# Four products of constants on TensorE behind the last sum of a norm, in a transformer stack on one core

## What was changed

A new helper issues `n` full float32 products of the constant 128x128 identity and a constant 128x512 pattern into a PSUM bank. It is called with n = 4 at the end of `pe_tail` of the LayerNorm (four places in the program) and of the RMS norm that has a product behind it (one place). The bank is the one that held the shift, whose last reader is the step that increments `pre`; the LayerNorm waits for that first. Nothing reads what the four products write.

```diff
--- before.py
+++ after.py
@@ -772,6 +772,12 @@
         inv_root(act, core.line[INV2][:], core.psum[MEAN_BANK], self.inv, core.param("eps_rms"))
 
 
+def keep_busy(core, pe, bank, n):
+
+    for _ in range(n):
+        pe.matmul(core.psum[bank], core.const("ident"), core.const("chunk"), start=True, stop=True)
+
+
 class LayerNorm:
 
 
@@ -812,6 +818,8 @@
         pe.matmul(core.psum[MEAN_BANK], mean, core.Y[:, KD - 1, :], start=False, stop=True).then_inc(s.delta, 1)
         pe.wait_ge(s.sq, KD)
         pe.matmul(core.psum[SQUARE_BANK], mean, core.line[SQ1][:], start=False, stop=True).then_inc(s.e2, 1)
+        pe.wait_ge(s.pre, KD - 2)
+        keep_busy(core, pe, SHIFT_BANK, 4)
 
     def dve_block(self, dve, evac, b):
         core, s, Y = self.core, self.s, self.core.Y
@@ -930,6 +938,8 @@
         core, s = self.core, self.s
         pe.wait_ge(s.sq, KD)
         pe.matmul(core.psum[SQUARE_BANK], core.const("mean"), core.line[SQ1][:], start=False, stop=True).then_inc(s.e2, 1)
+        if self.late:
+            keep_busy(core, pe, SHIFT_BANK, 4)
 
     def dve_block(self, dve, evac, b):
         evac.dve(dve, self.core, b, self.b0 + b)
```

## The computation

```python
for layer in range(2):
    h = mixer(x)                     # rwkv + block attention, then a dilated mixer
    x = layer_norm(ALPHA * x + h, ln1_g[layer], ln1_b[layer])
    x = layer_norm(ALPHA * x + sq_relu_mlp(x, mlp_w1[layer], mlp_w2[layer]), ln2_g[layer], ln2_b[layer])

a = rms_norm(x, ln_mix_pre)
mix = four_mixers(a @ w_in) @ w_out
x = x + rms_norm(mix, ln_mix_post)
a = rms_norm(x, ln_ffn_pre)
x = x + rms_norm((silu(a @ w_gate) * (a @ w_up)) @ w_down, ln_ffn_post)
```

## Baseline

| what | value |
|---|---|
| median of 3 runs | 2278.15 us (2276.5 to 2279.51) |
| the profiled execution: its own time | 2282.55 us |
| the profiled execution: span of the trace | 2280.7 us |
| TensorE matmul busy | 2141.1 us (94%) |
| VectorE busy | 1236.6 us (54%) |
| ScalarE busy | 819.8 us (36%) |
| DMA queue 1 (weights) | 165.45 MB, 22.1% of 16 engines |

### Its profile

The page is one execution under the profiler, slowest core; times in us unless marked ns, Lnnn a source line. Parts: engine busy times, 40 slices in busy tenths (PEclk is TensorE's granted clock), DMA queues, the critical chain, the costliest instruction groups (busy, mean ns, idle before and its releaser), DMA issues. The chain is left out here.

```text
span 2280.7 us, 30049 instructions
## 1 busy us (share of the span) xinstructions
PE 2141.1 (94%) x12236; PEld 1703.5 (75%) x12236; DVE 1236.6 (54%) x1696; ACT 819.8 (36%) x1294; POOL 262.0 (11%) x268
## 2 busy tenths in 40 slices
PE   7899988999999989999989999999998989999996
PEld 6776876778887778888767888876665667878875
DVE  5547655642343566766563543467568536533544
ACT  3344323531232434444352322352224444322322
POOL 0000001000001100000201860022342010000002
PEclk9999998999999999999999999999998889999998
DMA  6210002222232222222122222223111032223321
GB/s 221 66 65 28 3 3 75 83 95 96 95 98 78 74 83 74 74 72 67 56 85 95 93 102 93 93 97 97 48 54 33 1 129 74 96 83 110 100 76 63
DMA packets 51512, 178.65 MB, mean 78 GB/s; under 512 B 5752, under 2 KB 5752, under 8 KB 51120
## 3 DMA queue, kind: packets, MB, share of 16 engines
q1 hardware_dynamic: 47712, 165.45, 22.1%
q10 hardware_dynamic: 3168, 7.60, 0.9%
q0 software_dynamic: 496, 3.69, 0.4%
HBM read 172.51 MB, written 4.21 MB: 77 GB/s over the span
## 5 line engine op out<-in xcount | busy, mean ns | idle before, releaser
L1104 DVE TENSOR_TENSOR w_lo<-w_raw,w_hi 128x1024 fp32r<-128x1024 f32 (+1 forms) x320 | 410.7, 1285 | 753.3 <-ACT w_hi L1097 753.1
L1202 PE MATMUL banks<-xh,w_hi 128*128 128x512 f32 x1560 | 627.2, 402 | 3.6 <-PEq L213 3.6
L1204 PE MATMUL banks<-xh,w_lo 128*128 128x512 f32 x1560 | 612.0, 392 | 0.0
L1203 PE MATMUL banks<-xl,w_hi 128*128 128x512 f32 x1560 | 611.5, 392 | 0.0
L1097 ACT ACTIVATE w_hi<-w_raw 128x1024 fp32r<-128x1024 f32 (+1 forms) x320 | 328.6, 1029 | 727.6 <-PE banks L1204 688.3
L1202 PEld LDWEIGHTS banks<-xh,w_hi 128*128 128x128 f32 x1560 | 295.8, 190 | 87.5 <-issue 21.2
L1204 PEld LDWEIGHTS banks<-xh,w_lo 128*128 128x128 f32 x1560 | 295.0, 189 | 63.7
L1203 PEld LDWEIGHTS banks<-xl,w_hi 128*128 128x128 f32 x1560 | 295.7, 190 | 59.0 <-issue 1.7
L1202 PE MATMUL banks<-hh,w_hi 128*128 128x512 f32 x688 | 271.4, 394 | 11.7 <-DVE w_lo L1104 4.8
L1204 PE MATMUL banks<-hh,w_lo 128*128 128x512 f32 x688 | 269.2, 391 | 0.0
L1203 PE MATMUL banks<-hl,w_hi 128*128 128x512 f32 x688 | 268.8, 391 | 0.0
(11 more groups left out here) (501 smaller groups left out, 2672.7 us busy)
## 6 DMA issues: line engine op xcount, KB each, us to landing
w_raw<-in_w SPq DMA_DIRECT2D x128, 512.0 KB, 3.3
w_raw<-in_w_gu SPq DMA_DIRECT2D x44, 512.0 KB, 3.3
w_raw<-in_w_c_in SPq DMA_DIRECT2D x40, 512.0 KB, 3.2
w_raw<-in_w_ab_in SPq DMA_DIRECT2D x27, 512.0 KB, 3.2
w_raw<-in_w_in SPq DMA_DIRECT2D x25, 512.0 KB, 3.2
w_raw<-in_w_down SPq DMA_DIRECT2D x16, 384.0 KB, 3.0
w_raw<-in_w_down SPq DMA_DIRECT2D x16, 320.0 KB, 2.9
w_raw<-in_w_ab_out SPq DMA_DIRECT2D x8, 512.0 KB, 3.2
```

The source lines that it names most:

```text
L1104: dve.tensor_tensor(lo[:, 0:n], core.raw[u % RAW][:, 0:n], hi[:, 0:n].bitcast(F32), ALU.subtract).then_inc(core.split_ready, 1)
L1202: pe.matmul(bank, hi[:, w], src.xh[:, kk, :], start=kk == 0, stop=False)
L1203: pe.matmul(bank, hi[:, w], src.xl[:, kk, :], start=False, stop=False)
L1204: mm = pe.matmul(bank, lo[:, w], src.xh[:, kk, :], start=False, stop=last)
```

## On the chip

The kernel needs nearly the same time, 0.23% less.

The changed kernel took 2274.11 us (median of 20 runs), the kernel before 2279.69 us (20 runs beside them). The ratio is 0.9977, with a 95% interval of 0.997 to 0.9984: 0.23% faster, or 5.2 us, between 3.6 and 6.8 us. The forecast was 2271.8 us against 2278.15 us, which is 0.28% or 6.35 us.

The account below looks back on a forecast made before the run. TensorE was taken to bound the kernel around all five places. Gains of 4.95 us (three LayerNorms), 0 (fourth) and about 1.4 us (RMS norm) made 6.35 us off 2278.15: 2271.8 us, between 2268.5 and 2276.0 us.

Parts of the forecast that it names:

- That the constants fit into the pause: Behind the norms' last sums: four constant products take 3.4 to 3.9 us, ending by 420.0, before the product at 420.2.
- That the clock would hold: While constants fill the pause: clock stays at 1.00, as in a 4.5 us stretch with only 2.73 us busy.
- What a dip is worth: Behind a norm's pause: 0.50 granted over 3.3 us costs about 1.65 us; 4.95 us for three LayerNorms.
- That at the RMS norm the weight split leaves room for 1.4 us: Behind the RMS norm: split done at 1908.02, block's product ran at 1909.60, leaving room for about 1.4 us.
- That the fourth place brings nothing: Behind the fourth LayerNorm: gain 0, since the next block would wait for weights split only at 1537.47.
- The sum: Over all five places: 6.35 us of 2278.15, or 0.28%, expected to be kept.
- The range: Whole kernel: 2271.8 us, between 2268.5 and 2276.0 us; faster by over 0.2% 0.73, within 0.2% 0.23, slower 0.04.

## Looking back

### Why the prediction was right, and by how much each term missed

**The cause of the gain.** The kernel became 0.23% faster (interval 0.16% to 0.30%, 20 runs of each) because TensorE's clock no longer falls to its lower level, 1.2 GHz, behind the pause of a norm. Before, TensorE idled 4.0 us between the last sum and the next product's first tile, and behind the first LayerNorm the next 3.3 us then ran at a granted clock of 0.50. With the four products of constants the clock is 1.00 in that stretch at all five places. The pause itself kept its length: 5.02 us from the start of the last sum to the first product in both kernels. With products of 8 columns in place of 512, so the same instructions with almost none of the work, all five dips came back and nothing was won: ratio 1.0017, interval 1.0 to 1.0034. That isolates TensorE's work in the pause as the cause.

The Trainium skill, page "TensorE: Matmul & The Clock Gate", section "Why this matters for your kernels", advises against gaps without matmuls between bursts, since the clock falls back behind them. The trace agrees for the pauses of 4.0 us, behind all five of which it fell.

**That the constants fit into the pause.** Right. The forecast was 3.4 to 3.9 us and an end by 420.0; they took 3.60 us, from 416.32 to 419.92, and the product began at 420.48 after 0.56 us of idleness. With eight products, 7.03 us long, the clock held just as well, but the product began 2.3 us later and the kernel was slower than before, ratio 1.0044 (1.0021 to 1.0067).

**That the clock would hold.** Right for four products, but the row it was argued from (1.00 in a stretch of 4.5 us with 2.73 us busy) carries less than it was made to. The longest idle piece in that stretch was 1.38 us; the filled pause left 0.56 us idle, and so lay inside what the row shows. With two products, which left 2.28 us idle, the clock fell at two of the five places and held at three in one execution. A single stretch in which the clock held does not show that a longer gap is safe.

**What a dip is worth.** Slightly over-sized. A dip costs 1.71 us of full clock in the records, and 1.65 us was forecast for each of the first three LayerNorms. From the last sum to the next product's fourth block they won 1.54, 1.56 and 1.50 us, together 4.60 and not 4.95 us. A part of the difference is that a product does not take twice as long at the lower clock, as the forecast assumed: in the dip behind the first LayerNorm the products start 0.43 us apart (421.18, 421.61, 422.04) and at full clock 0.23 us apart (423.92, 424.15), so each costs 0.20 us more and not 0.23. The rest stays open.

**That at the RMS norm the weight split leaves room for 1.4 us.** It won 1.36 us, but not for the stated reason, so the close number is luck. With the four products the split of the fourth block's weights ended 0.20 us before TensorE began that block, without a wait: the split did not limit the gain. The stretch from the last sum to the fourth block took 21.52 us, as long as at the first three LayerNorms. The gain was smaller because there was less to win: before the change the clock here fell about 0.45 us before the product began (0.55 granted in the 0.50 us ahead of it), so that piece of the dip lay in the pause and cost nothing.

**That the fourth place brings nothing.** Right, and for the stated reason. There the clock held too, and TensorE ended the first three blocks earlier, but then waited 1.06 us for `w_lo` of the fourth block, which ScalarE and VectorE split only behind the norm's tail. From sum to fourth block it was 23.05 us before and 23.04 us after. When this one weight unit was split ahead of the tail, the wait disappeared and the same stretch took 21.88 us. Most of the gain had turned into that wait; the remaining 0.36 us against the 21.52 us of the other places was not traced to a cause.

**The sum.** The five places give 5.97 us where 6.35 was forecast; the timed ratio gives 5.2 us, between 3.6 and 6.8. The two agree within the interval. The trace shows no stage that gives the won time back. From the last sum of the first LayerNorm to that of the second 367.54 us passed before and 365.89 us after, from the third to the fourth 366.09 and 364.58 us, and from that of the RMS norm to the end 393.98 and 392.65 us: each time what the place won, to within about 0.1 us. The stages behind the second and the fourth LayerNorm became shorter by 2.74 and 3.35 us, more than the 1.56 and 0.01 us of their places. They hold dips elsewhere whose number differs between the two executions, so that the surplus is not counted as the change's gain.

**The range.** The forecast of 2271.8 us stood against a median of 2278.15 us from 3 runs; over 20 runs the kernel before had 2279.69 us. That accounts for 1.5 of the 2.3 us between the forecast and the measured 2274.11 us, and the size of the gain for the rest. That the kernel would be faster by over 0.2% is likely but not certain from the timed runs, as the interval reaches from 0.16% to 0.30%.

### What to carry to other kernels

Where TensorE pauses for a few microseconds and then sets the pace, look at the granted clock behind the pause: work for nobody in the pause can be cheaper than the dip, if it ends just before the real work can start. Measure the pause and the filler in the trace first, because here too little held the clock only sometimes, and too much cost more than the held clock gave back. And follow each place to the next wait: where another engine delivers the next operand no earlier, a faster TensorE wins nothing until that operand's preparation is moved as well.

### What was not expected of the hardware

The clock also falls where TensorE has not paused at all. Windows of the kernel before: 7 us ahead of a dip, the dip, 7 us behind it, and another one 41 us later:

```profile
1594.00:1601.00 7.00, 7.00 (x27) 1.00 0.00 0
1601.00:1605.00 4.00, 4.00 (x11) 0.57 0.35 131
1605.00:1612.00 7.00, 7.00 (x29) 1.00 0.00 0
1635.00:1642.00 7.00, 7.00 (x27) 1.00 0.00 0
1642.00:1646.00 4.00, 4.00 (x12) 0.57 0.37 131
```

Each costs 1.70 us, as much as a dip behind a pause. The changed kernel had three such dips, again 41 us apart, at 1592, 1633 and 1674 us, the kernel with two products one in the same stage (at 1575 us) and the kernel before the two shown. Why they come, and why their number changes, stays open. Such dips make part of the spread of the timed runs: the 20 of the changed kernel went from 2268.46 us at a mean granted clock of 0.975 to 2278.19 us at 0.970. A change worth 5 us can therefore be seen in a stretch of the trace long before it is seen in single times.
